# Two transformer blocks on one core: the pace of the expert visits, and five modulations moved between the steps of the first routing

## What was changed

`PACE` goes from 6.6 to 7.4. The allowance of a routing step becomes 3.6 for tiles 1 and 2 and 9.4 for the others (it was 8.4 for all). Modulations 13 to 17 are computed at the steps "top 0", "top 2", "pairs 0", "pairs 2" and "keys 0" of tile 0's routing; before, they stood at the last stage of the merge, "out2", "n2", "query" and "scores".

```diff
-PACE = 6.6
+PACE = 7.4
...
-        MODS_AT = {"zf": [2], "dc": [3], "v": [4], "heads": [5], "roots": [6], "normed": [7], **{("merge", i): [8 + i] for i in range(6)},
-                   "out2": [14], "n2": [15], "query": [16], "scores": [17]}
+        MODS_AT = {"zf": [2], "dc": [3], "v": [4], "heads": [5], "roots": [6], "normed": [7], **{("merge", i): [8 + i] for i in range(5)},
+                   "top 0": [13], "top 2": [14], "pairs 0": [15], "pairs 2": [16], "keys 0": [17]}
...
             def routes(n):                                  # TensorE
 
                 for i in range(2, len(STEPS) - 1):
-                    beat((STEPS[i], n), 8.4)
+                    beat((STEPS[i], n), 3.6 if n in (1, 2) else 9.4)
+                    if n == 0:
+                        mods_at("c0", STEPS[i])
...
                 for step in STEPS[at:-1]:                   # VectorE
                     route(n, step)
                     beat(step, n)
+                    if n == 0:
+                        mods_at("c0", step)
...
                     beat(step, n)                           # ScalarE
+                    if n == 0:
+                        mods_at("c0", step)
```

## The program it belongs to

```python
def adaln(cond, w_mod, b_mod):
    return jnp.split(jax.nn.silu(cond) @ w_mod + b_mod, 6, axis=-1)

def peer_ffn(h, w_query, sub_keys, u_tab, v_tab):
    ...
    def chunk(hc):                                   # 128 tokens
        q = (hc @ w_query).reshape(PEER_CHUNK, PEER_HEADS, 2, D_KEY // 2)
        s = jnp.einsum('chpd,hpnd->chpn', q, sub_keys).astype(jnp.float32)
        s_top, i_top = lax.top_k(s, PEER_TOPK)
        ...
        best, pos = lax.top_k(cand, PEER_TOPK)
        eid = jnp.take_along_axis(cand_id, pos, axis=-1)
        gate = jax.nn.softmax(best, axis=-1).astype(hc.dtype)
        u = jnp.take(u_tab, eid, axis=0)             # 128 rows of 1024 for each token
        act = jax.nn.gelu(jnp.einsum('chkd,cd->chk', u, hc)) * gate
        v = jnp.take(v_tab, eid, axis=0)
        return jnp.einsum('chk,chkd->cd', act, v)

def second_block(x, c, ctx, c_ctx, ...):
    for i in range(DEPTH_2):
        ...                                          # adaln for x and for ctx
        x, ctx = mixer_sublayer(x, ctx, ...)
        x = x + gt2[:, None, :] * peer_ffn(modulate(rmsnorm_2(x, ...), sh2, sc2), ...)
        if update_ctx:
            ctx = ctx + cgt2[:, None, :] * peer_ffn(modulate(rmsnorm_2(ctx, ...), csh2, csc2), ...)
    return x
```

## Where the time went without the edit

| | |
|---|---|
| median of 3 runs | 3842.49 us (3840.03 to 3845.69) |
| profiled execution | 3815.89 us, its span 3814.1 us |
| PE, DVE, ACT, POOL busy | 69%, 47%, 13%, 39% of the span |
| DMA | 1047 MB, mean 275 GB/s; gathers 880.90 MB |
| DVE dot product of one token (L956) | x768, mean 1222 ns |
| PE spread (L404) and outputs (L419) | 584.7 and 542.2 us busy |
| modulation matmuls (L506) | 18 times 32, 74.5 us busy |

### Profiler output for the unedited kernel

One profiled execution on the slowest core, in us unless ns is written; L12 is line 12 of the kernel. 1 busy time (PEld: TensorE's weight loads), 2 busy tenths in 40 slices (PEclk: granted clock), 3 DMA queues, 4 the chain that ended last, 5 costly groups with the idle time before them and its releaser, 6 DMA issues.

```text
span 3814.1 us, 35130 instructions
## 1 busy us (share of the span) xinstructions
PE 2645.9 (69%) x11672; PEld 1358.8 (36%) x11672; DVE 1781.0 (47%) x4443; ACT 502.4 (13%) x1117; POOL 1485.6 (39%) x1577
## 2 busy tenths in 40 slices
PE   4889746989999888885565555557788545555555
PEld 3367513456666533675121000004377400000000
DVE  1521585443433577216775444443711785444444
ACT  1220101320100124101021000002210100000000
POOL 0000045443444443200556666661000056666665
PEclk8899867889999998998577666668699756666666
DMA  7668468878999985631789999993023189999998
GB/s 256 231 229 313 178 244 321 320 275 316 354 354 349 338 306 191 224 133 57 269 330 359 361 364 359 354 362 133 34 94 122 43 318 365 359 362 362 354 362 328
DMA packets 325907, 1047.09 MB, mean 275 GB/s; under 512 B 27424, under 2 KB 38752, under 8 KB 325728
## 3 DMA queue, kind: packets, MB, share of 16 engines
q0 software_dynamic: 240192, 880.90, 62.2%
q1 hardware_dynamic: 85536, 163.95, 12.3%
HBM read 1043.70 MB, written 1.05 MB: 274 GB/s over the span
## 4 chain that ended last, share of the span: by engine, by line
PE 35%; DVE 22%; issue 14%; another core or an unknown queue 12%; PEld 6%; DMA 6%; ACT 2%; PEldq 2%; SPq 1%; DVEq 0%; POOL 0%; ACTq 0%; POOLq 0%
PE ps L381 15%; DVE UV L956 7%; PEld ps L381 6%; PE ps L404 6%; PE ps L419 6%; DMA W<-in_w_in 4%; PE ps L373 3%; PEldq L368 2%; DVE arena L1194 2%; ACT arena L1517 1%; DVE arena L1290 1%; DVE arena L1293 1%; DVE arena L1299 1%; PE ps L683 1%
## 5 line engine op out<-in xcount | busy, mean ns | idle before, releaser
L956 DVE SCALAR_TENSOR_TENSOR UV<-ps,UV 128x1024 f32<-128x1024 f32 x768 | 913.5, 1222 | 1029.4 <-remote 516.1
L1920 POOL DMA_INDIRECT UV<-in_u_tab,idxT x768 | 727.5, 947 | 1510.1 <-DVEq L1379 752.3
L404 PE MATMUL ps<-hs,selb 96*128 96x512 bf16 x1536 | 584.7, 493 | 726.2 <-DVE UV L956 386.0
L1930 POOL DMA_INDIRECT UV<-in_v_tab,idxT x768 | 725.6, 945 | 424.2 <-issue 207.3
L381 PE MATMUL ps<-H,W 128*128 128x256 f32 (+2 forms) x3296 | 686.9, 371 | 71.7 <-DMA W<-in_w_in 43.8
L381 PEld LDWEIGHTS ps<-H,W 128*128 128x128 f32 (+1 forms) x3296 | 588.7, 199 | 185.2 <-issue 59.7
L404 PEld LDWEIGHTS ps<-hs,selb 96*128 96x128 bf16 x1536 | 122.7, 107 | 1304.6 <-DVE UV L956 730.1
L419 PE MATMUL ps<-UV,acts 128*32 128x512 f32 x3072 | 542.2, 787 | 21.3 <-DMA UV<-in_v_tab,idxT 11.2
L381 PE MATMUL ps<-arena,W 128*128 128x256 f32 (+1 forms) x1632 | 372.4, 386 | 21.7 <-issue 11.1
L381 PEld LDWEIGHTS ps<-arena,W 128*128 128x128 f32 (+1 forms) x1632 | 306.0, 190 | 107.2 <-issue 61.9
L1517 ACT ACTIVATE arena<-ps 128x512 f32<-128x512 f32 (+7 forms) x310 | 167.6, 550 | 1001.9 <-PE ps L381 786.0
(11 more groups left out here) (162 smaller groups left out, 1732.3 us busy)
## 6 DMA issues: line engine op xcount, KB each, us to landing
W<-in_w_in SPq DMA_DIRECT2D x30, 2048.0 KB
UV<-in_w_mod POOLq DMA_DIRECT2D x24, 2048.0 KB, 14.3
W<-in_w_ff SPq DMA_DIRECT2D x16, 2048.0 KB
UV<-in_w_ada POOLq DMA_DIRECT2D x12, 2048.0 KB, 12.0
W<-in_w_out SPq DMA_DIRECT2D x8, 2048.0 KB
W<-in_w_query SPq DMA_DIRECT2D x6, 2048.0 KB
UV<-in_u_tab,idxT POOLq DMA_INDIRECT x768
UV<-in_v_tab,idxT POOLq DMA_INDIRECT x768
```

The source lines that it names most:

```text
L404: last = mm(ps[:, HB + 2 * (tok % 2) + hf, :], one, hs[:, n % 2, t // GROUP, hf * 512:(hf + 1) * 512], start=True, stop=True)
L956: dve.scalar_tensor_tensor(out=Us[:, j, :], in0=ps[:, b:b + 2, :].rearrange("p a b -> p (a b)"), scalar=1.0, in1=Us[:, j, :], op0=MUL, op1 ...
L1920: pool.indirect_dma_start(Us[:, j, :], None, A["u_tab"], off).then_inc(sem(f"u_arrived{j}"), 16)
L1930: pool.indirect_dma_start(Vs[:, j, :], None, A["v_tab"], off).then_inc(sem(f"v_arrived{j}"), 16)
```

## Timing with the edit

New time over old: 1.008, so slower.

The changed kernel took 3870.40 us (median of 4 runs, 3866.99 to 3872.44) against 3841.26 us before (3839.73 to 3845.69): ratio 1.008, 95% interval 1.0061 to 1.0098, so 29 us slower. I had predicted 3809 us.

What follows compares the result with a forecast made beforehand. Before the first routing TensorE works in order and VectorE waits; streams behind the third and last routing are DMA-bound at about 0.95. 15 + 27 - 26 + 18 = 34 us, 3842 to about 3809 us, range 3772 to 3840.

Steps and rivals of the forecast that it cites:

- Taking modulations out of the path ahead of the first routing gives 19 us: Before the first routing: without "query" and "scores" modulations VectorE starts 10 us earlier; merge 5 and "out2" give 9 us together.
- The five fit into the first routing, for 4 us of additions: First routing: TensorE busy 11.44 of 53 us, DMA 0.23, so five modulations fit; VectorE pays 0.8 us each; net 15 us.
- Nine visits fewer in the second routing gain 27 us: Second routing with its hidden stage: visits fall from 16 to 7, at about 2.9 us each, 27 us gained.
- Two more visits in the first block and x0, for 6 us, and 18 us regained by spacing: First block and x0's mixer: 2 more visits cost 6 us; sparser visits return about 18 of 100 and 27 us idle.
- Seven visits in the third routing's stage, about 20 us: Third routing's stage: 7 visits where there were none, about 20 us given back.
- The slower case that I named: Third-routing visits wait for table rows, 10 us each for 7; late modulation loads stall the first; near 3860 us; slower 0.09.

## Afterwards

### Why the prediction was wrong

The main cause has two halves, and nothing regained the time of either. First, all visits of the context must be done before tile 2's experts are known, and each lengthens the stage it stands in: 3.4 us in the second routing, 2.5 us in the first block and the start of x0's mixer, 3.1 us in the rest of that mixer, 4.4 us in tile 2's routing. The new pace and allowances took 22 visits out of the first two places and put them back in the last two; alone they made the kernel 16 us slower (ratio 1.0038). Second, the five modulations that were moved into the first routing made it end 18 us later; alone they made the kernel 11 us slower by the medians (ratio 1.002). Together they delayed the expert ids of tile 2 by 31 us in the trace, and the kernel took 29 us more, where I had forecast 34 us less.

**Taking modulations out of the path ahead of the first routing gives 19 us.** Half right. From c0's second norm to VectorE's first routing step the time fell from 40.8 to 32.1 us, 8.7 against the 10 forecast. The 9 us for the two modulations in the merge and behind it were worth nothing: the norm came at 397.7 to 402.6 us in the five traces with the modulations moved, and at 398.7 to 400.2 in the three without. In the first one's place TensorE waited 4.19 us for weights. In the changed kernel's timeline, after which stands the same group of matmuls in the kernel before:

```profile
368.23 17.11 PE L381 MATMUL ps<-arena,W 128*128 128x256 f32 x64 [4.19 <-DMA W<-in_w_out]
```

```profile
366.25 13.98 PE L381 MATMUL ps<-arena,W 128*128 128x256 f32 x64
```

The 64 matmuls behind the wait also took 17.11 us instead of 13.98: the granted clock was 0.50, the level of 1.2 GHz, from 368.2 to 372.0 us, and 1.00 for the same matmuls before. With a second wait of 2.08 us ahead of the norm that is 9.4 us, against the two modulations' 8.6 us that were taken out.

**The five fit into the first routing, for 4 us of additions.** Wrong, and this is the step that failed most: with the 19 us above it was to leave 15 us of gain at the end of the first routing, and the trace has 18 us of loss. I read that TensorE was busy 11 of 53 us and DMA 0.23 in that stretch and took the room for a fit. The steps took 54.2 us before (439.7 to 493.9) and 77.9 after (433.8 to 511.7). Of the 23.7 us more, 14.4 are one wait of VectorE for TensorE transposes that stand behind the next tile's queries, 3.7 another behind late weights, and 4 the additions. The Trainium skill, page "PSUM — Partial Sum Buffer", section "Engine vs sequencer instructions", calls VectorE's queue strictly first in, first out; the trace agrees: during the 14.4 us the scores for the next step lay ready in SBUF, and nothing of that step ran (ScalarE had copied the last of them by 435.2 us, and VectorE's next step began at 454.4).

The order alone was not all of it. With modulation 13, and then 13 and 14, put ahead of the next tile's queries on TensorE, the stretch from the norm to the ids shrank only from 110.0 to 105.3 and 104.9 us, against 95.0 before. What remained was mostly DMA: in the second of these kernels VectorE waited 8.35 and 5.32 us for modulations whose weights were late. Before the change the last modulations' weights came while TensorE did the norm, the transposes and the queries (DMA 0.95 at 350 GB/s from 395 to 425 us). Their buffers come free only when an earlier modulation is done, so doing modulations later makes the loads later as well. They then met the first block's weights: 16.8 MB in 46 us, DMA at 0.98, with 13 and 14 put ahead. How many of the five could be moved without this cost was not measured.

**Nine visits fewer in the second routing gain 27 us.** Right: 30.8 us with the visits changed alone, 3.4 us for each, where I had said 2.9.

**Two more visits in the first block and x0, for 6 us, and 18 us regained by spacing.** Wrong. From the first norm of the first block to x0's second norm there were 112 visits before and 112 after, not two more, and the time rose by 7.7 us with the visits changed alone (1118.5 to 1126.2), where I had forecast a fall of 12. The size is loose: the three traces with the old pace have 1115.1 to 1122.0 us, the five with the new one 1123.8 to 1128.6, and none shows a fall. The wider spacing returned nothing, because it left the idle time of TensorE as it was: 98 us of 968 before and 92 of 935 after, although DMA fell from 0.85 to 0.81, and 24 and 34 us in the stretch behind. TensorE was busy for 0.90 of the long stretch in both.

**Seven visits in the third routing's stage, about 20 us.** Sized at half. There were nine, and they took 39.7 us, 4.4 each. Two of the visits' dot products stood ahead of VectorE's first step and waited 10.4 and 7.0 us for TensorE, which did the next tile's queries first. Taking the visits away from those queries alone moved the wait behind the first step (10.9 us) and gained 3 us; with no visit at those queries nor at the first four steps ("top 0" to "top 3"), and all of that allowance at the eight later ones, the same nine visits took 25.6 us, 2.8 each, near the forecast price of a visit. With this and modulations 13 and 14 put ahead of the queries the kernel was still 0.49% over before (0.34 to 0.63), 19 us. Its trace has 9 us of them by the ids of tile 2, where the first routing alone was still 10 us longer, and 5 more in the streams behind; the rest stays open.

The slower case that I named, visits in the third routing that wait for their tables' rows and late loads in the first, had the right direction, and its 3860 us lies nearer to 3870 than my 3809. That was in part luck. In the third routing VectorE's dot products waited for TensorE's spread rows, not for table rows, and a visit cost 4.4 us, not 10; in the first the late loads cost 3.7 us of VectorE's time and the order on TensorE 14.4.

### What to carry to other kernels

Work moved into an engine's idle time can still hold up the engine that waits for it, if that one has other work behind it in its queue: here 0.8 us of additions held it up for 14.4 us. Check, for each piece moved, what stands ahead of it on the engine that produces it, and not the busy share of the stretch. Where a quantity of side work must be done before a milestone, making it sparser early makes it denser late (here 22 visits); compare the cost of one piece at both places before choosing a pace. Loads whose buffers come free with the work they feed move together with that work, so ask which other transfers they meet at the new place.

### What the hardware showed

- While six 2 MB loads of modulations and two of weights were served, DMA moved 365 GB/s over 46 us, in the kernel with modulations 13 and 14 put ahead of tile 1's queries. The Trainium skill, page "DMA: Bandwidth & Descriptors", section "Where 436 GB/s comes from", gives about 358 GB/s as the HBM side's limit for a core and says that this side binds for transfers between HBM and SBUF; these 46 us lie a little above it, and the measurement decides.
- After TensorE had waited 4.19 us for weights, its granted clock was 0.50 from 368.2 to 372.0 us, and 64 matmuls that took 13.98 us before took 17.11.
- The unchanged kernel took 3844 us in one session and 3820 us in another, 0.6% apart, more than the effect of either half of this change. In the traces a difference stands in the streams of gathers: from 3200 to 3700 us DMA moved 355 GB/s in the changed kernel and in the four kernels traced in the first of these sessions, 359 and 360 in the two traced in the second, and 360 in the first trace of the kernel before.
